# First layer's values on seven banks during the modulation, with one bank for the modulation

### What does this kernel compute?

```python
for l in range(DEPTH):                                   # DEPTH = 2
    sh_l, sc_l, g_l = jnp.split(jax.nn.silu(c) @ w_mod[l] + b_mod[l], 3, axis=-1)
    sh_c, sc_c, g_c = jnp.split(jax.nn.silu(c_ctx) @ w_mod[l] + b_mod[l], 3, axis=-1)
    hl = xl * (1.0 + sc_l[:, None, :]) + sh_l[:, None, :]
    hc = xc * (1.0 + sc_c) + sh_c
    ...
    parts_l = jnp.split(hl @ w_in[l], SPLIT_POINTS, axis=-1)
    ql, kl, vl = ..., ..., _v_heads(parts_l[6])
    ...                                                  # attention, convolution, pooling
    xl = _layernorm(DEEPNORM_ALPHA * xl + g_l[:, None, :] * out_l, ln_g[l], ln_b[l])
...                                                      # the second block
```

### What does the change do?

Two value units go with each quarter of the modulation instead of one. The first holds a quarter of the inner dimension for heads 0 to 3 and fills four banks (four token blocks); the second holds the same quarter for heads 4 to 7 and fills three banks (token blocks 0 to 2). The modulation runs on `gemm_bank[0]` alone, and each group waits for the one before it. The fourth token block of heads 4 to 7 is made afterwards from four units that are streamed a second time. The modulation units beside other work start at weight unit 14 instead of 6.

```diff
-W_OUT0 = W_IN0 + 56
+W_OUT0 = W_IN0 + 60
-V_UNITS = 8
+V_UNITS = [12, 8]
-PAIRS = 66
-AHEAD = 74
+PAIRED = 14
+PAIRS = 74
+AHEAD = 78
 def mod_place(u):
-    return u + u // 8 + (u % 8 >= 4) if u < 32 else 2 * u - 26 if u < 92 else u + 74
+    if u < 8:
+        return u
+    if u < 32:
+        return 10 * (u // 8) - 1 + u % 8 + (u % 8 >= 4)
+    return 2 * u - 18 if u < 92 else u + 78
 def weight_place(n):
-    if n < 6:
-        return 9 * n + 4 if n < 4 else n + 32
-    return 2 * n + 27 if n < PAIRS else n + 92 if n < AHEAD else n + MODS
+    if n < 7:
+        return 10 * (n // 2) + (8 if n % 2 == 0 else 13)
+    if n < PAIRED:
+        return n + 32
+    return 2 * n + 19 if n < PAIRS else n + 92 if n < AHEAD else n + MODS
...
-        v_banks = [[att[2:6], att[0:4]], [[*att[3:6], gemm_bank[1]], att[0:4]]]
+        v_banks = [[att[2:6], [*att[0:2], gemm_bank[1], att[2]]], [[*att[3:6], gemm_bank[1]], att[0:4]]]
...
             for kq in range(4):                         # ScalarE
                 for b in range(2):
-                    if kq:
-                        act.wait_ge(mod_done, 2 * (kq - 1) + b + 1)
-                    take_mod(2 * kq + b, b)
-                    if b == 0:
-                        split(Unit(kq))
+                    take_mod(2 * kq + b, 0)
+                    if kq and b == 0:
+                        split(Unit(2 * kq - 1))
                 act.wait_ge(mod_done, 2 * kq + 2)
                 for k in range(4 * kq, 4 * kq + 4, 2):
                     round_even(k)
                     act.wait_ge(h_odd, k // 2 + 1)
                     act.activation(x[:, k + 1, 0, :], h_tmp[1], ACT.Copy).then_inc(xhi_done, 1)
+                    if k % 4 == 0:
+                        split(Unit(2 * kq))
...
             for kq in range(4):                         # VectorE
                 for b in range(2):
-                    modulation(2 * kq + b, 4 * kq + KT * b, b)
-                    if b == 0:
-                        split(Unit(kq))
+                    modulation(2 * kq + b, 4 * kq + KT * b, 0)
+                    if kq and b == 0:
+                        split(Unit(2 * kq - 1))
                 for k in range(4 * kq, 4 * kq + 4, 2):
...
                     rest_x(0, k, h_tmp[0], x, WIDE)
                     rest_x(0, k + 1, h_tmp[1], x, WIDE)
+                    if k % 4 == 0:
+                        split(Unit(2 * kq))
...
             def mod_beside(n):                          # TensorE
-                group = 8 + (n - 6) // 4
-                if n % 4 == 2:
+                if n < PAIRED:
+                    return None
+                group = 8 + (n - PAIRED) // 4
+                if n == PAIRED:
+                    pe.wait_ge(v_out, 7)
+                elif n % 4 == 2:
                     pe.wait_ge(mod_done, group)
-                mod_product(26 + n, 1)
+                mod_product(18 + n, 1)
...
+            def value_both(kq, group, g):
+                value_half(Unit(2 * kq + group), g, kq, v_banks[0][group], 0, x, rows_of=range(4 - group))
...
             for kq in range(4):
                 for b in range(2):
+                    if kq + b:
+                        pe.wait_ge(mod_done, 2 * kq + b)
+                    for q in range(4):
+                        mod_product(8 * kq + 4 * b + q, 0)
                     if kq:
-                        pe.wait_ge(mod_done, 2 * (kq - 1) + b + 1)
-                    for q in range(4):
-                        mod_product(8 * kq + 4 * b + q, b)
-                    if kq and b == 0:
-                        value_half(Unit(kq - 1), 0, kq - 1, v_banks[0][0], 0, x)
+                        value_both(kq - 1, b, 0)
                     if kq + b == 0:
                         pe.wait_ge(const_in, 16)
-                    mod_collect(2 * kq + b, b)
-                    if kq and b == 1:
-                        value_half(Unit(kq - 1), 1, kq - 1, v_banks[0][0], 0, x)
+                    mod_collect(2 * kq + b, 0)
+                    if kq:
+                        value_both(kq - 1, b, 1)

             def values(l):
                 first = W_IN[l]
                 if l == 0:
-                    for g in range(2):
-                        value_half(Unit(3), g, 3, v_banks[0][0], 0, x)
+                    for group in range(2):
+                        for g in range(2):
+                            value_both(3, group, g)
+                    pe.wait_ge(v_out, 1)
+                    for kq in range(4):
+                        for g in range(2):
+                            value_half(Unit(8 + kq), g, kq, v_banks[0][1], 0, x, rows_of=range(3, 4))
+                    return
...
```

More of the change, by code:

```diff
@@ L53 @@
 WEIGHTS = W_MLP + 4 * 32
-V_UNITS = 8
+V_UNITS = [12, 8]
 V_UNITS2 = 16
-PAIRS = 66
-AHEAD = 74
+PAIRED = 14
+PAIRS = 74
+AHEAD = 78
 PLACES = AHEAD + MODS
 def mod_place(u):
-    return u + u // 8 + (u % 8 >= 4) if u < 32 else 2 * u - 26 if u < 92 else u + 74
-def weight_place(n):
-    if n < 6:
-        return 9 * n + 4 if n < 4 else n + 32
-    return 2 * n + 27 if n < PAIRS else n + 92 if n < AHEAD else n + MODS
+    if u < 8:
[3 more added lines that the diff above has]
+    return 2 * u - 18 if u < 92 else u + 78
+def weight_place(n):
+    if n < 7:
[3 more added lines that the diff above has]
+    return 2 * n + 19 if n < PAIRS else n + 92 if n < AHEAD else n + MODS
 def taken_before(n):
-    return n - V_UNITS if n < W_IN1 else n - 2 * V_UNITS if n < W_IN2 else n - 2 * V_UNITS - V_UNITS2
+    return n - (V_UNITS[0] if n < W_IN1 else sum(V_UNITS) if n < W_IN2 else sum(V_UNITS) + V_UNITS2)
 IN_SLOTS = [("q", 0), ("k", 0), ("ag", 0), ("pu", 0), ("cu", 0), ("q", 1),
@@ L409, in in_slots @@
                 for s, (kind, half) in enumerate(IN_SLOTS):
-                    found.append((Unit(W_IN[l] + V_UNITS + SLOTS * p + s), s, kind, p, half, l == 0 or kind == "k"))
+                    found.append((Unit(W_IN[l] + V_UNITS[l] + SLOTS * p + s), s, kind, p, half, l == 0 or kind == "k"))
             return found
@@ L459, in windows @@
                 pool.dma_start(pool_sb[:, :], pool_w[4 * l + g]).then_inc(pool_w_in, 16)
-                pool.wait_ge(z_used, Unit(W_IN[l] + V_UNITS + SLOTS * g + 3).taken + 1)
+                pool.wait_ge(z_used, Unit(W_IN[l] + V_UNITS[l] + SLOTS * g + 3).taken + 1)
                 row = res[:, 4 * g + 3, (0 if l == 0 else TOK):WIDE].rearrange("p (n t) -> p n t", t=TOK)
@@ L557, in take @@
                     act.wait_ge(mod_done, MOD_GROUPS - 1)
-                elif not unit.early(V_UNITS + 1):
+                elif not unit.early(V_UNITS[0] + 1):
                     act.wait_ge(z_used, unit.taken + 1 - unit.back)
@@ L572, in split, with take_v @@
                 round_half(unit, 1)
-            def take_v(l, group):
-                act.wait_ge(half_used, 2 * (W_IN[l] + 4 * group + 3) + 2)
-                for t in range(4):
+            def take_v(l, group, rows, unit):
+                act.wait_ge(half_used, 2 * unit + 2)
+                for t in rows:
                     bank = v_banks[l][group][t]
@@ L589, in values @@
                 first = W_IN[l]
+                if l == 0:
+                    for n in (7, 8):
+                        split(Unit(n))
+                    take_v(0, 0, range(4), 6)
+                    split(Unit(9))
+                    take_v(0, 1, range(3), 7)
+                    for n in range(10, 14):
+                        split(Unit(n))
+                    take_v(0, 1, range(3, 4), 11)
+                    return
                 split(Unit(first + 4))
-                take_v(l, 0)
+                take_v(1, 0, range(4), first + 3)
                 for n in range(5, 9):
@@ L594, in values @@
                 split(Unit(first + 9))
-                take_v(l, 1)
+                take_v(1, 1, range(4), first + 7)
             def slot(unit, gate=None, wide=True, after=None, last=False, gain=None):
@@ L710, in after @@
                                 late_tile(k)
-                    if l == 0 and unit.fixed % 4 == 1:
-                        take_mod(6 + unit.fixed // 4, 1)
+                    if l == 0 and unit.fixed > PAIRED and unit.fixed % 4 == 1:
+                        take_mod(8 + (unit.fixed - PAIRED) // 4, 1)
                     slot(unit, gate=gate, wide=wide, after=after)
@@ L747, in layer_out @@
                 for k in range(KT):
-                    if l == 0 and k in (1, 5, 9):
-                        take_mod(20 + k // 4, 1)
+                    if l == 0 and k % 4 == 1:
+                        take_mod(19 + k // 4, 1)
                     if k == KT - 1:
@@ L1068, in values @@
             def values(l):
[L1070 to L1073, removed]
+                for n in range(W_IN[l] + 4 if l else 7, W_IN[l] + V_UNITS[l] + 2):
+                    split(Unit(n))
             for kq in range(4):
                 for b in range(2):
-                    modulation(2 * kq + b, 4 * kq + KT * b, b)
-                    if b == 0:
```

(56 more changed lines are left out.)

### What did one profiled run look like?

One profiled execution on the slowest core, in us unless ns is written; L12 is line 12 of the kernel. 1 busy time (PEld: TensorE's weight loads), 2 busy tenths in 40 slices (PEclk: granted clock), 3 DMA queues, 4 the chain that ended last, 5 costly groups with the idle time before them and its releaser, 6 DMA issues.

```text
span 3040.1 us, 41337 instructions
## 1 busy us (share of the span) xinstructions
PE 2946.0 (97%) x15214; PEld 2404.4 (79%) x15214; DVE 1806.2 (59%) x2931; ACT 1304.3 (43%) x1995; POOL 99.8 (3%) x156
## 2 busy tenths in 40 slices
PE   6899999999999899999998999999999999999998
PEld 2677777777777688888786888887888888888886
DVE  2235545454544546777786577878877556565564
ACT  2223233333332444444556544545556435454453
POOL 0000010101000001110100000000000000000000
PEclk7899999999999999999999999999999999999999
DMA  9634334343444423333443545444455455555553
GB/s 377 271 139 166 152 154 162 144 165 141 166 167 184 148 97 124 140 143 136 148 180 125 192 155 180 153 180 155 167 190 195 176 185 193 193 185 196 186 193 125
DMA packets 75570, 518.98 MB, mean 171 GB/s; under 512 B 8736, under 2 KB 11296, under 8 KB 13856
## 3 DMA queue, kind: packets, MB, share of 16 engines
q1 hardware_dynamic: 71296, 505.44, 44.9%
q0 software_dynamic: 2688, 8.91, 0.8%
q10 hardware_dynamic: 1440, 2.60, 0.2%
HBM read 514.82 MB, written 2.10 MB: 170 GB/s over the span
## 4 chain that ended last, share of the span: by engine, by line
PE 90%; DVE 5%; ACT 2%; DMA 2%; issue 1%; ACTq 0%; DVEq 0%; POOLq 0%; POOL 0%
PE bank L1673 24%; PE bank L1676 12%; PE bank L1663 9%; PE bank L1665 9%; PE bank L1664 9%; PE bank L1988 4%; PE bank L1989 4%; PE bank L1990 4%; PE bank L1695 3%; PE bank L1696 3%; PE bank L1697 3%; PE bank L1706 3%; DVE w_lo L1002 2%; DMA raw<-stream 1%; PE bank L1785 1%; PE bank L1820 1%
## 5 line engine op out<-in xcount | busy, mean ns | idle before, releaser
L1002 DVE TENSOR_TENSOR w_lo<-raw,w_hi 128x1024 fp32r<-128x1024 f32 x768 | 929.0, 1224 | 665.9 <-ACT w_hi L549 664.5
L549 ACT ACTIVATE w_hi<-raw 128x1024 fp32r<-128x1024 f32 x768 | 808.1, 1058 | 811.2 <-DMA raw<-stream 344.5
L1663 PE MATMUL bank<-x,w_hi 128*128 128x512 f32 x1152 | 457.7, 397 | 4.7 <-DVE x L1051 3.7
L1664 PE MATMUL bank<-x,w_hi 128*128 128x512 f32 x1152 | 449.6, 390 | 0.0
L1665 PE MATMUL bank<-x,w_lo 128*128 128x512 f32 x1152 | 449.6, 390 | 0.0
L561 ACT ACTIVATE z<-bank 128x512 f32<-128x512 f32 x256 | 153.4, 599 | 429.8 <-PE bank L1676 272.6
L1673 PE MATMUL bank<-xs,w_hi 128*128 128x512 f32 x1280 | 328.2, 398 | 7.4 <-DVE xs L1051 7.4
L1663 PEld LDWEIGHTS bank<-x,w_hi 128*128 128x128 f32 x1152 | 216.6, 188 | 96.8 <-issue 52.2
L1673 PEld LDWEIGHTS bank<-xs,w_hi 128*128 128x128 f32 x1280 | 231.4, 190 | 49.9 <-issue 7.6
L1673 PE MATMUL bank<-mlp_x,w_hi 128*128 128x512 f32 x1024 | 257.1, 393 | 0.0
L1665 PEld LDWEIGHTS bank<-x,w_lo 128*128 128x128 f32 x1152 | 216.6, 188 | 46.6
(11 more groups left out here) (278 smaller groups left out, 3430.5 us busy)
## 6 DMA issues: line engine op xcount, KB each, us to landing
raw<-stream SPq DMA_DIRECT2D x480, 1024.0 KB, 4.8
res<-tokens POOLq DMA_DIRECT2D x8, 512.0 KB, 8.5
work<-tokens POOLq DMA_DIRECT2D x16, 256.0 KB, 6.9
out<-res SPq DMA_DIRECT2D x8, 256.0 KB, 3.1
gain_sb<-final_gain ACTq DMA_DIRECT2D x1, 1024.0 KB, 7.0
table_sb<-tables ACTq DMA_DIRECT2D x1, 640.0 KB, 6.2
pool_sb<-pool_w POOLq DMA_DIRECT2D x8, 64.0 KB, 3.8
work<-lam_in ACTq DMA_DIRECT2D x1, 256.0 KB, 3.4
```

What stands on the lines that cost most here:

```text
L549: own.inc(act.activation(w_hi[:, 2 * unit.parity + g, :], raw[:, unit.slot, g * HALF:(g + 1) * HALF], ACT.Copy), hi_done, 2 * unit.number ...
L1002: own.inc(dve.tensor_tensor(w_lo[:, n, :], raw[:, unit.slot, g * HALF:(g + 1) * HALF], w_hi[:, n, :].bitcast(F32), ALU.subtract), lo_done, ...
L1663: pe.matmul(bank[:, :], hi, operand[:, k, 0, :], start=k == 0, stop=False)
L1664: pe.matmul(bank[:, :], hi, operand[:, k, 1, :], start=False, stop=False)
```

### How fast was the old version?

| what | before |
|---|---|
| median of three runs | 3043.56 us |
| profiled execution / its span | 3041.85 us / 3040.1 us |
| TensorE busy, share of the span | 2946.0 us, 97% |
| VectorE busy | 1806.2 us, 59% |
| ScalarE busy | 1304.3 us, 43% |
| mean rate of the DMA engines | 171 GB/s, 518.98 MB |
| granted clock, mean | 0.983 |

### What was predicted before the run?

Up to about 130 us the weight stream and hand-overs bound the kernel, later TensorE. Quarters of 34 us from 47 us put the first input unit at 170.5 instead of 184.4 us; 1.5 of 14 us lost: 3031 us, 3024 to 3039.

### Did it help?

The edit hardly moved the run time (-0.4%).

The kernel after takes 3031.32 us (median of six runs, 3028.35 to 3035.87); the kernel before, timed beside it, 3043.44 us. The ratio is 0.996, with a 95% interval from 0.995 to 0.997: 12.1 us faster.

What follows compares the result with a forecast made beforehand.

Steps and rivals of the forecast that it cites:

- Hand-overs set the quarter; the same matmul count moves 36 more into each quarter.: Modulation quarters: collect, split, 4.74 us load and products set 30.2 us; value matmuls stay 384, a quarter covers 84 instead of 48.
- A quarter lasts 34 us, at most 35.: Modulation quarter after the change: 28.9 us of TensorE work at full clock, expected to last 32 to 35 us, say 34.
- the right kind of wait: In a modulation quarter: the same load still waits for a weight's split, with more value matmuls in front of it.
- The first quarter ends 3 us later, at 47 us.: First modulation quarter: unit 0 is split after the second group, the twelfth modulation unit waits for its slot; some 3 us later.
- From the start of the last quarter to the first input unit 55.5 us (115 to 170.5).: After two quarters bring 115 us, the remaining value work ends at about 170.5 us, against 184.4 us before.
- The forecast's own terms behind the 115 us (16, 9, 19 and 11): 16 us of the four-bank half, 9 of the three-bank half, 19 for the last unit pair, 11 for the eighth streamed twice.
- 1.5 us lost where two input units share a bank with no product between them.: Input units behind the values: about 1.5 of the 14 us won go there; the rest is kept, TensorE being full.
- One bank stalls every group and the clock stays low; a quarter lasts 42 us and the kernel takes 3054 us.: Rival in the modulation: groups wait, half the values run at 0.43 us a matmul; slower overall was given 0.06.
- the work of a quarter at the full clock, 20.6 us: Modulation quarter before the change: 48 x 0.23 + 8 x 1.00 + 2 x 0.80 = 20.6 us of TensorE work.

### Why the prediction came out as it did

**Main cause.** 108 value matmuls (24.8 us at 0.23 us each) moved from a stretch in which TensorE is always busy into one in which it waits and in part runs at its lower clock. There they took the place of waits and of slow work, so they cost about half of their length: where the first input unit (the unit behind the values) begins, 12.4 of the 24.8 us are won, and 12.1 us in the timed kernel. With 92 of these matmuls (21.2 us) left out of the new kernel, the quarters of the modulation still lasted 34.2 and 32.0 us (34.5 and 36.1 with them), and the kernel was only 4.6 us faster (5.4 us up to the first input unit). Up to the first input unit TensorE then waited 7.0 us more, and 8.2 us of the work taken out came back as slower work, at a granted clock of 0.85 instead of 0.96. The rest of the price is 7.0 us: the kernel without these 92 matmuls begins its first input unit at 166.6 us, and 184.4 less 24.8 us would be 159.6. It holds the loads and splits of the second value units, the 16 matmuls that stayed and the lower clock of that run, which no run takes apart.

**How much of it is the clock.** Idle matmuls put into the waits raise the granted clock to 1.00 from the second quarter on in both kernels and make them 7.4 us (before) and 6.7 us (after) faster. At this equal clock the change still brings 11.1 us by the timed medians, and 9.0 us at the point where the first input unit begins, where it brings 12.4 us without idle matmuls. So the clock is not all of the gain. The traces of the two kernels without idle matmuls divide the 12.4 us in another way: TensorE begins the stretch 0.4 us earlier, waits 4.8 us less in it, and does the same matmuls in 7.1 us less, at a granted clock of 0.96 instead of 0.90. Both are readings of the same runs. At a clock of 1.00 the kernel before meets its loads sooner and waits for them (one product waited 2.12 us for a load that took 12.14 us, where it had not waited), so the full clock took only 7.8 us from its stretch. How much is put down to the clock therefore depends on which of the two is taken out first, 3.4 or 7.1 of 12.4 us (by the timed medians, 12.1 us without idle matmuls and 11.1 with them, it is 1.0), and no run here gives one share.

Point by point:

- *The forecast, 3031 us (3024 to 3039).* Measured 3031.32 us.
- *Hand-overs set the quarter; the same matmul count moves 36 more into each quarter.* Shown in part. With most of these matmuls left out the quarters hardly became shorter (34.2 and 32.0 us), but the granted clock fell to 0.79 in them, so the hand-overs were not alone. With idle matmuls in either kernel, at a clock of 1.00, a quarter is 6 to 7 us longer after the change than before.
- *A quarter lasts 34 us, at most 35.* Measured 34.5 and 36.1 us; the second lies outside. The forecast named the right kind of wait, a load that waits for a weight's split, but kept it where it had been. In the new kernel the longest one follows the second group: collect, modulation, two blocks of x, split of the four-bank unit, load. From 65.39 to 76.90 us this chain is 11.5 us long, with only some 4 us of value matmuls and 3 us of products to cover it, and the wait that is left was 2.56 us once and 4.68 us the next time. After the latter the product took 1.93 us instead of 1.00.
- *The first quarter ends 3 us later, at 47 us.* This step failed: it ended at 43.88 us, 0.4 us earlier than before. The load that waits for the split of unit 0 was there as forecast (split at 34.14 us, load until 42.29 us), but what stands ahead of it also became shorter. With no weight unit among the first eight places of the stream, the last product of the second group began at 27.38 us instead of 30.30 us.
- *From the start of the last quarter to the first input unit 55.5 us (115 to 170.5).* It took 57.5 us (114.52 to 172.02). The half with four banks took 17.5 us instead of 16, since it began at the lower clock: 0.43 us a matmul where the sum had 0.23. Another 0.60 us went into a wait for the split of the last pair of units. The forecast's own terms behind the 115 us (16, 9, 19 and 11) add up to 170.0 us, not 170.5.
- *1.5 us lost where two input units share a bank with no product between them.* One wait of 0.73 us.
- *One bank stalls every group and the clock stays low; a quarter lasts 42 us and the kernel takes 3054 us.* Not so: the quarters of the new kernel lasted 34.5 and 36.1 us at a granted clock of 0.98 and 0.93, where the kernel before had 0.85 and 0.86. The kernel before with its modulation on one bank took 3043.76 us, a ratio of 0.9997 (0.9988 to 1.0006).

The errors had opposite signs: 3.1 us too late at the start, 2.6 us too short over two quarters, 2.0 us too short behind them. Their sum put the first input unit at 170.5 us; it began at 172.0. Behind it the forecast gave away 1.5 us, and the spans lost 1.2. So it was in part luck that the time came out within 0.4 us of the forecast. What the sum lacked was a term for the clock: it set the work of a quarter at the full clock, 20.6 us, beside a quarter of 30.2 us, and took the difference for waiting. In the kernel before, the waits from 43.9 us on come to only 15.5 us for three quarters; the rest of that difference is work at 0.43 us a matmul and 1.87 us a collect.

### What carries over to other kernels?

Work moved into a stretch that is paced by hand-overs can cost less than its length there, here about half; price it by taking it out again and seeing whether the stretch gets shorter, and read the granted clock beside it, as it can fall with the work. When a stretch mixes short waits with matmuls, part of what looks like work is the same work at half speed. Idle matmuls in the waits compare two kernels at one clock, and here they were worth 7 us on their own in either kernel. They do not give the clock's share by themselves, as here the faster TensorE met its loads sooner and waited for them.

### What did the runs show of the hardware?

Waits that are short one by one brought TensorE down to the lower of its two clock levels (1.2 GHz instead of 2.4). In the kernel before, waits of 1.57 and 2.85 us with one product between them were followed by a product of 1.98 us, a collect of 1.87 us and some twelve matmuls at 0.43 us; with idle matmuls in these waits the same steps took 1.11, 1.05 and 0.23 us.

```profile
54.17 1.07 PE L1706 MATMUL bank<-raw,cond_x 128*32 128x512 f32 x8 [1.57 <-DMA raw<-stream]
58.09 1.94 PE L1706 MATMUL bank<-raw,cond_x 128*32 128x512 f32 x8 [2.85 <-DMA raw<-stream]
```

The Trainium skill, page "TensorE: Matmul & The Clock Gate", section "HAM oscillation — how this bites in real kernels", describes a kernel that falls back to the lower clock in each wait for its loads. The traces here agree in part. The granted clock was 0.85 and 0.86 in two stretches of the kernel before that have such waits, and 1.00 with idle matmuls in them; but not each wait brought it down, as the product behind the 1.57 us still took 1.07 us.

A faster TensorE also met the stream: with idle matmuls in the kernel before, one load took 12.14 us, and the DMA engines' share rose from 0.89 to 0.95 in the stretch from 44 to 79 us.
